# HGRN2 and mLSTM layer: decays in halves over two heads, the state's store on ScalarE, and two projections in another mLSTM turn

**Profiler page.** The page is one execution under the profiler, slowest core; times in us unless marked ns, Lnnn a source line. Parts: engine busy times, 40 slices in busy tenths (PEclk is TensorE's granted clock), DMA queues, the critical chain, the costliest instruction groups (busy, mean ns, idle before and its releaser), DMA issues.

```text
span 1189.3 us, 21143 instructions; the slowest of 8 cores (1181.7 to 1189.3 us)
## 1 busy us (share of the span) xinstructions
PE 905.6 (76%) x6698; PEld 511.9 (43%) x6698; DVE 639.6 (54%) x1294; ACT 450.3 (38%) x864; POOL 310.8 (26%) x440
## 2 busy tenths in 40 slices
PE   1176877586767786764569979997898799889997
PEld 1143644253444444442335444444444445444443
DVE  3263656546373737373415663566456646566655
ACT  2235343425142424240225542544354434532222
POOL 4131040504123232323331242124213322330000
PEclk9988978688888878875769987998799889989999
DMA  9994022140514141315232262225222535566843
GB/s 177 229 189 79 2 39 72 30 116 20 95 36 116 31 112 34 96 33 131 76 106 62 81 143 58 78 83 143 57 72 82 147 72 130 123 165 134 186 167 113
DMA packets 88344, 116.40 MB, mean 98 GB/s; under 512 B 7930, under 2 KB 69918, under 8 KB 87728
## 3 DMA queue, kind: packets, MB, share of 16 engines
q1 hardware_dynamic: 73776, 88.81, 26.0%
q0 software_dynamic: 14464, 26.24, 13.9%
HBM read 105.46 MB, written 35.81 MB: 119 GB/s over the span
## 4 chain that ended last, share of the span: by engine, by line
PE 53%; DVE 15%; DMA 11%; issue 9%; ACT 6%; POOL 5%; DVEq 0%; POOLq 0%; SPq 0%; ACTq 0%
DVE arena L707 4%; PE bD L517 3%; DMA arena<-xp 3%; DMA arena<-rsd 3%; PE bC L1871 3%; PE bA L517 3%; PE bD L1871 3%; PE bC L517 2%; PE bA L1871 2%; PE bB L1871 2%; PE bB L1224 2%; POOL mixT L1180 2%; PE bC L1224 2%; DMA mixT<-w_ada 2%; PE bD L1224 2%
## 5 line engine op out<-in xcount | busy, mean ns | idle before, releaser
L495 POOL TENSOR_TENSOR arena<-arena,rowmask_s 64x2048 bf16<-64x2048 bf16 x8 | 41.7, 5213 | 243.9 <-DVE arena L770 243.9
L1618 DVE SCALAR_TENSOR_TENSOR arena<-arena,gbc,bUT 128x512 f32<-128x512 f32 x64 | 47.5, 743 | 66.8 <-PE bUT L1338 66.7
L1606 DVE SCALAR_TENSOR_TENSOR arena<-arena,gbc,bUT 128x514 f32<-128x514 f32 x60 | 44.9, 748 | 63.4 <-PE bUT L1317 63.2
L682 ACT ACTIVATE arena<-arena 128x512 bf16<-128x512 f32 x32 | 20.2, 630 | 151.1 <-DVE arena L755 151.1
L707 DVE TENSOR_TENSOR_SCAN arena<-msk,arena 128x512 f32<-128x512 f32 (+1 forms) x40 | 62.2, 1604 | 11.3 <-ACT arena L639 11.3
L1180 POOL TENSOR_TENSOR mixT<-arena 128x512 bf16<-128x512 f32 (+1 forms) x40 | 38.7, 987 | 95.4 <-DVE arena L1738 95.4
L1494 ACT ACTIVATE arena<-arena 128x256 bf16<-128x256 f32 x64 | 26.5, 415 | 96.5 <-DVE arena L1611 96.5
L517 PE MATMUL bA<-hT,wbuf 128*128 128x512 bf16 (+1 forms) x208 | 48.1, 382 | 19.0 <-DVE mixT L918 13.2
L475 POOL TENSOR_TENSOR mixT<-mixT,arena 128x512 bf16<-128x512 bf16 (+1 forms) x40 | 39.0, 992 | 72.4 <-DMA arena<-rsd 72.3
L517 PE MATMUL bC<-hT,wbuf 128*128 128x512 bf16 (+1 forms) x200 | 43.0, 362 | 15.2 <-ACT arena L629 13.5
L517 PE MATMUL bD<-hT,wbuf 128*128 128x512 bf16 (+1 forms) x200 | 50.7, 404 | 5.0 <-DVE mixT L885 5.0
(11 more groups left out here) (482 smaller groups left out, 2314.4 us busy)
## 6 DMA issues: line engine op xcount, KB each, us to landing
arena<-sC SPq DMA_DIRECT2D x64, 256.0 KB, 2.8
oCs<-arena SPq DMA_DIRECT2D x64, 256.0 KB, 2.9
arena<-xp SPq DMA_DIRECT2D x16, 512.0 KB, 10.0
ohs<-arena SPq DMA_DIRECT2D x8, 1024.0 KB, 5.7
arena<-rsd SPq DMA_DIRECT2D x32, 256.0 KB, 4.7
wbuf<-xp SPq DMA_DIRECT2D x16, 512.0 KB, 4.5
wbuf<-w_h POOLq DMA_DIRECT2D x12, 512.0 KB, 8.0
mixT<-w_ada POOLq DMA_DIRECT2D x5, 1024.0 KB, 24.4
```

The source lines that it names most:

```text
L495: e.tensor_tensor(out=kexp, in0=kdtok2[m % 2][0:64, 0, :].unsqueeze(1).to_broadcast([64, 16, 128]), in1=rowmask.unsqueeze(2).to_broadcast( ...
L1606: e.scalar_tensor_tensor(out=Cst, in0=Cst, scalar=gbc[:, 4 * (j - 1) + i, hm:hm + 1], in1=U, op0=ALU.mult, op1=ALU.add)._wait_ge(s["mU_p"] ...
L1618: e.scalar_tensor_tensor(out=Cin[r % 3], in0=Cin[r % 3], scalar=gbc[:, 16 + b, hm:hm + 1], in1=bUT.rearrange("p (a b) -> p a b", a=2)[:, : ...
```

**Old kernel.**

- median of 3 runs: 1192.7 us (1191.5 to 1197.5)
- the profiled execution: 1190.9 us
- its span: 1189.3 us
- TensorE busy: 905.6 us (76%)
- VectorE busy: 639.6 us (54%)
- ScalarE busy: 450.3 us (38%)
- GpSimd busy: 310.8 us (26%)

**Task.**

```python
f = lb + (1.0 - lb) * sigmoid(hf);  logf = log(f)             # HGRN2, 8 heads of 128
G = cumsum(logf); k = 1 - f
A = (q * exp(G)) @ (k * exp(-G)).T, causal                    # within a chunk
o = A @ v + (q * exp(G)) @ S
S = exp(G_last) * S + (k * exp(G_last - G)).T @ v
y_h = head_rms(o) * silu(hz)
...
xc = silu(causal_conv4(mu) + b); q, k = blockdiag(xc); v = blockdiag(mu)   # mLSTM, 4 heads of 256
s = (q @ k.T) * D
h = (inter * (q @ C) + s @ v) / max(|den|, exp(-m))
C = dec * C + (wC * k).T @ v;  n = dec * n + sum(wC * k)
y_m = (head_rms(sigmoid(mo) * h) + skip * xc) * silu(mz)
out = x + gate * ([y_h, y_m] @ w_out)
```

**Change tried.**

1. **Start.** The load of x tile 8 waits for the fourth block of `w_ada`. The gate's part of `w_ada` is read by GpSimd after head 0's weights, into other buffers; its matmuls move from slot 2 to slot 8, their transposes from slot 4 to 11. Head 0's logarithm of half 0 and its first two scans move into the start.
2. **Decays.** The two halves run in different slots. Logarithm of half 0 and scans 0, 1 in slot 2; exp of half 0 with its `eGL` in slot 3, the negative exp and the logarithm of half 1 behind the square there; `kt` of half 0 and scans 2 to 4 in slot 4 behind the mask; exp, negative exp and `kt` of half 1 in slot 0 of the head itself, ahead of the next gates. The gate projections stand as groups 0, 1; 2; 3, 4. A tanh waits only for its own half's `kt`. GpSimd makes `kd` of half 0 ahead of `kexp` and that of half 1 behind the `Sin` decay, and `mixn` ahead of both.
3. **Rounds.** 0 and 1 stand in slot 0, behind the query projection and behind `kdT`; 2 and 3 in slot 1, around its first gate projection.
4. **Gated output.** `mix` of slot n - 2 stands ahead of the state's updates in slots 0 to 2 and behind them in 3 and 4, instead of at the end of the slot before.
5. **The prompt state's store** is issued by ScalarE behind its copy of the state; VectorE waits for it before the fourth update only, which is the one that writes the block stored.
6. **mLSTM.** The `mu` projections and the convolution of the first prompt group (j = 1) move into the head's sample turn (j = 0). SiLU of `mz` waits for one half of the output product for each of its own halves. The first key copy goes ahead of the last square. The state's rounding of unit j = 1 is GpSimd's first step in the turn.

```diff
+                if i == 8:
+                    e.wait_ge(s["ld_wa3"], 16)
...
-                if i == 11:
-                    for b in range(2):
-                        e.wait_ge(s["ada_p"], b + 1)
...
+        def pool_pro_gate(e):
+
+            e.dma_start(out=wgA, in_=w_ada_v[:, 0:6, 2048:3072]).then_inc(s["ld_wg0"], 16)
+            e.dma_start(out=wgB, in_=w_ada_v[:, 6:8, 2048:3072]).then_inc(s["ld_wg1"], 16)
...
-            for m in range(2, 5):
-                act_h_gates(e, m)
+            act_h_gates(e, 2)
+            e.wait_ge(s["xn"], 17)
+            act_h_ln(e, 0, 0)
+            act_h_gates(e, 3)
...
+            e.wait_ge(s["consts"], 8)
+            dve_h_scan(e, 0, 0)
+            dve_h_scan(e, 0, 1)
...
-            return [] if h == 7 or u > 2 else [5 * h + 5 + x for x in ((0, 1), (2, 3), (4,))[u]]
+            return [] if h == 7 or u > 2 else [5 * h + 5 + x for x in ((0, 1), (2,), (3, 4))[u]]
...
-                e.wait_ge(s["S_v"], 16 * (h + 1))
-                e.dma_start(out=ohp[h], in_=S4[:, 3, :]).then_inc(s["st_ohp"], 16)
...
-            pool_h_kd(e, 0)
+            pool_h_kd(e, 0, 0)
+            pool_h_kd(e, 0, 1)
             for h in range(8):
                 pool_h_w(e, h)
+                if h == 0:
+                    pool_pro_gate(e)
+                if h == 4:
+                    e.dma_start(out=wbd, in_=wbdd).then_inc(s["ld_wbd"], 16)
+                if h >= 2:
+                    pool_h_mixn(e, h - 2)
                 if h == 7:
                     pool_m_w(e)
-                if h >= 2:
-                    pool_h_mixn(e, h - 2)
+                if h < 7:
+                    pool_h_kd(e, h + 1, 0)
                 m = 5 * h + 4
                 e.wait_ge(s["kdt_v"], m + 1)
...
-                if h < 7:
-                    pool_h_kd(e, h + 1)
                 e.tensor_tensor(out=Sin, in0=Sin, in1=eGL2[h % 2][:, 16:32].unsqueeze(2).to_broadcast([128, 16, 128]),
                                 op=ALU.mult)._wait_ge(s["Sb_a"], m + 1).then_inc(s["Sdec_g"])
+                if h < 7:
+                    pool_h_kd(e, h + 1, 1)
...
-                if n == 2:
+                if n == 8:
                     pe_pro_gate(e)
                 pe_g(e, n)
-                if n == 4:
...
-                if n < NH:
-                    for j, m in enumerate(t_work(n)):
-                        pe_h_gates(e, m)
                 p = n - 1
                 ph, pu = p // 5, p % 5
-                if 2 <= n and pu == 0 and ph:
-                    for rnd in range(4):
-                        pe_h_round(e, ph - 1, rnd)
+                rounds = n >= 6 and u == 1
+                if rounds:
+                    pe_h_round(e, h - 1, 2)
+                if n < NH:
+                    for m in t_work(n):
+                        if m % 5 == 0:
+                            e.wait_ge(s["ld_wt%d" % (m // 5 % 2)], 16 * (m // 10 + 1))
+                        pe_h_proj(e, "hf", m, wt2[m // 5 % 2], 0).then_inc(s["gate_p"])
+                        if rounds:
+                            pe_h_round(e, h - 1, 3)
+                        pe_h_proj(e, "hz", m, wt2[m // 5 % 2], 1).then_inc(s["gate_p"])
+                if rounds and h >= 7:
+                    pe_h_round(e, h - 1, 3)
                 if 1 <= n <= NH and pu < 4:
                     e.wait_ge(s["kdt_v"], p + 1)
...
+                if n and u == 0:
+                    pe_h_round(e, h - 1, 0)
+                if n < NH:
...
+                if n and u == 0:
+                    pe_h_round(e, h - 1, 1)
...
-                e.wait_ge(s["kt_v"], 2 * h)
+                e.wait_ge(s["kt_v"], 2 * (h - 1) + half_of(u))
...
+            ins = e.activation(out=eGL2[h % 2][:, 8 * half:8 * half + 8], in_=Gt[:, 1024 * half:1024 * half + 1024].rearrange("p (c l) -> p c l", l=128)[:, :, 127], func=AF.Exp)
+            if half:
+                ins = e.activation(out=eGL2[h % 2][:, 16:32], in_=Gt[:, 2048:2112].rearrange("p (c l) -> p c l", l=4)[:, :, 3], func=AF.Exp)
+            ins.then_inc(s["eGL_a"])
+
+        def act_h_expn(e, h, half):
+            lo, hi = ((0, 1024), (1024, 2112))[half]
+            e.wait_ge(s["eGL_a"], 2 * h + half + 1)
             e.activation(out=Gt[:, lo:hi], in_=Gt[:, lo:hi], func=AF.Exp, scale=-1.0, bias=hbv[:, h, 3:4])._wait_ge(s["eg_a"], 2 * (2 * h + half) + 1).then_inc(s["eg_a"])
...
+                if n < NH and u == 0:
+                    act_h_exp(e, h, 1)
+                    act_h_expn(e, h, 1)
+                if n < NH and u == 2 and h < 7:
+                    act_h_ln(e, h + 1, 0)
...
+                    if pu == 3:
+                        e.dma_start(out=ohp[ph], in_=S4[:, 3, :]).then_inc(s["st_ohp"], 16)
...
                 if n < NH and u == 3 and h < 7:
-                    act_h_ln(e, h + 1)
-                if n < NH and u == 4 and h < 7:
                     act_h_exp(e, h + 1, 0)
...
-                if n < NH and u == 4:
-                    if h < 7:
-                        act_h_exp(e, h + 1, 1)
-                    if h:
-                        act_h_rstd(e, h - 1)
+                if n < NH and u == 3 and h < 7:
+                    act_h_expn(e, h + 1, 0)
+                    act_h_ln(e, h + 1, 1)
+                if n < NH and u == 4 and h:
+                    act_h_rstd(e, h - 1)
...
-                if 2 <= n and pu == 0 and ph:
-                    dve_h_states(e, ph - 1)
+                if 2 <= n and u < 3:
+                    dve_h_mix(e, n - 2)
+                if n >= 6 and u == 1:
+                    for rnd in range(1, 4):
+                        dve_h_states(e, h - 1, rnd)
+                if n < NH and u == 0:
+                    dve_h_kt(e, h, 1)
+                if n < NH and u == 2 and h < 7:
+                    dve_h_scan(e, h + 1, 0)
+                    dve_h_scan(e, h + 1, 1)
...
-                    if ph:
-                        e.wait_ge(s["st_ohp"], 16 * ph)
                     for i in range(4):
+                        if ph and pu == 0 and i == 3:
+                            e.wait_ge(s["st_ohp"], 16 * ph)
...
+                if 2 <= n <= NH + 1 and u >= 3:
+                    dve_h_mix(e, n - 2)
...
-                    if h < 7:
-                        for j in ((), (), (), (0, 1), (2, 3, 4))[u]:
-                            dve_h_scan(e, h + 1, j)
...
+                if n and u == 0:
+                    dve_h_states(e, h - 1, 0)
...
-                    if u == 4 and h < 7:
-                        dve_h_kt(e, h + 1)
+                    if sample and h < 7:
+                        dve_h_kt(e, h + 1, 0)
+                        for j in range(2, 5):
+                            dve_h_scan(e, h + 1, j)
...
+                if f < NM and f % 5 == 1:
+                    pool_m_round(e, f, 0)
+                if front and f % 5 == 0 and f:
+                    e.wait_ge(s["cv_p"], 2 * f)
+                    e.wait_ge(s["V_p"], banks_before(f))
...
-                    pe_m_wide(e, "mu", f, 0, 0).then_inc(s["mu_p"])
+                    if j != 1:
+                        pe_m_wide(e, "mu", f, 0, 0).then_inc(s["mu_p"])
                 if back:
                     pe_m_A(e, n)
-                if front:
+                if front and j != 1:
                     pe_m_wide(e, "mu", f, 1, 0).then_inc(s["mu_p"])
+                if front and sample:
+                    pe_m_wide(e, "mu", f + 1, 0, 0).then_inc(s["mu_p"])
                 if it == NM + 1:
...
+                if front and sample:
+                    pe_m_wide(e, "mu", f + 1, 1, 0).then_inc(s["mu_p"])
...
-                if front:
+                if front and j != 1:
                     pe_m_conv(e, f, 0)
                     pe_m_conv(e, f, 1)
...
+                if front and sample:
+                    pe_m_conv(e, f + 1, 0)
+                    pe_m_conv(e, f + 1, 1)
...
+                if front and sample:
+                    act_m_mu(e, f + 1, 0)
...
+                        if not sample and same_buffer(f) > 0:
+                            e.wait_ge(s["mix_g"], 2 * out_index(same_buffer(f)) + kc + 1)
+                        if sample and kc == 1:
+                            act_m_mu(e, f + 1, 1)
...
+                if front and sample:
+                    act_m_xc(e, f + 1)
...
+                if front:
+                    act_m_kp(e, f, 0)
                 if chunks:
                     act_m_sq(e, n, 3)
                 if front:
-                    act_m_kp(e, f, 0)
```

165 lines of the change are left out of this document (82 added, 83 removed).

**Predicted.** No engine is full; waits between engines, all costing time on TensorE, bound the kernel. Terms 18.5 + 30 + 5 (head 7) + 7 + 20 + 13 = 93.5; 1190.9 - 93.5 + 1.8 = 1099.2 us, range 1076 to 1129.

**Outcome.** Faster: a run takes 6.1% less time than it did.

The changed kernel takes **1120.9 us** (median of 3) against 1192.7: 71.8 us less, a ratio of 0.939 (95% interval 0.935 to 0.944). The forecast was 1099.2, the range 1076 to 1129. The direction and most of the size were right; 21.7 us of the 93.5 did not come. Which terms fell short is the question of the experiments.

A forecast was written before the change was run, and what follows sets the result against it.

The forecast's parts named there:

- store of the prompt's state: HGRN heads 3 and 7: ScalarE issuing the store early removes VectorE's waits before the update; 18.5 us (15 to 21).
- head boundaries, heads 1 to 6: Six HGRN head boundaries: earlier state copy, shorter gate-to-query chain and split rounds give 5 us each; 30 (12 to 45).
- start: Kernel start: reading the gate's part of w_ada later lets the last x tile land earlier; 7 us (2 to 9).
- mLSTM turn: Groups 1 to 3: projections and convolutions moved into the sample's turn save 6 us each, group 0 2; 20 (8 to 26).
- two small orders: Full mLSTM turns: earlier key copy and SiLU 0 cut TensorE's waits, 0.8 and 1.1 us eight times; 13 (6 to 16).
- (b): Head boundary, first gate projection to query projection: 14.2 us becomes 11.1, so 3.1 less.
- rival 1: Head boundaries: GpSimd holds the ports through two instructions and table loads bite; 28 us less gain, 1127 us; chance 0.15.
- (c): Head boundary, sample rounds: two stand beside a full projection, two still wait; gain 1.8 us, and 1 for the clock.
- (a): Head boundary, slot 3: two full scans leave the place ahead of the updates; state copy some 2.5 us earlier.
- (d): Head boundary, losses: slot 2's query projection waits about 1.4 us behind a logarithm and table loads; a slow projection costs 1.
- clock (3): HGRN periods: shorter waits spare the second low-clock spell, 1.7 us per slow projection; 24 us more gain, 1075; chance 0.10.
- slower case (4): HGRN heads: GpSimd's half-0 product, behind late norm products, delays every head, 14 us each; about 1200 us; chance 0.03.

The follow-up runs named there:

- the variant with the small spread: Changed kernel, with GpSimd spreading the sample keys of heads 1 to 7 for one sequence instead of sixteen: 1124.3 us, ratio 0.943.

**Why the prediction was right, and where it was not.**

| term | forecast | found |
|---|---|---|
| store of the prompt's state | 18.5 (15 to 21) | 14 by the run (3 to 14), 8 to 9 by the HGRN stage in its trace |
| head boundaries, heads 1 to 6 | 30 (12 to 45) | some 24, by the trace, 8 of them in waits that the prediction does not name |
| head 7 | 5 | 15.5 together with its part of the store (16.8 forecast) |
| start | 7 (2 to 9) | 4.3 to the first attention (6.2 on the average core) |
| mLSTM turn | 20 (8 to 26) | 8.8 by the run |
| two small orders | 13 (6 to 16) | 11.7 by the run |

(The found boundary is what the periods of heads 0 to 6 leave: 32.4 us, less 8.7 for head 3's wait on the store as the prediction counted it. The terms overlap: they can't be added up to the 71.8.)

**The store** was right in mechanism and sized too high, below its stated range. The waits are real and all gone, but the term took them for their price, and from one core. Head 3's wait of 9.71 us is that of core 3 alone; core 1 of the same execution, which ended at 1189.2 us against 1189.3, has this instead (VectorE's timeline):

```profile
317.92 0.29 DVE L752 COPY arena<-bUT 128x128 f32<-128x128 f32 x1 [1.57 <-DMA ohp<-arena]
```

Taking 8.7 us off core 3 would have shortened the kernel by 0.1. Head 7's wait is on every core, 11.3 to 14.9 us. But there, too, the store's place was not the only cause: SyncE's broadcast reads ran beside 1.5 MB of mLSTM weights, issued ahead of the norm products. With the store back on SyncE and those loads behind the products, as the change has them, it is 4.89, and head 7 takes 28.1 us instead of 27.6. So most of head 7's 15.5 us came with other parts of the change; the order of the weights' loads is the likely one, which no run tests alone. What I did not see either is that the wait would spread over more heads once these are shorter; that costs nothing where the store is early. The 2 us taken off for the sample state's reload did not come. In head 7 the reload landed late, since the mLSTM weights were being read beside it, but ScalarE waited only 0.6 us for it.

**The head boundary, (b), the chain from gate to query.** This is the step that failed: 11.1 us forecast, 13.75 found. It took "the order seen at 404.90, where the instruction already queued got through", and priced the scans at 2.2 and 0.3 with only GpSimd's product (1.89) between them. The scans waited for the spread of the keys as well. The row cited for the order does not carry it: what got through before 404.90 was the second full scan, while the short scan, the instruction priced at 0.3, is recorded with 3.62 in that very row. I had the held scan as rival 1 with a chance of 0.15 and too dear in sum, since the boundary had other gains (and with seven boundaries where the term has six). By the Trainium skill, SBUF — State Buffer, "Who interferes with whom", whoever issues first holds the shared pair of ports for a whole instruction. On the whole instruction held, 2.85 and 3.62 beside GpSimd against 1.20 and 0.27 without it agree, and that should have weighed more. On who goes first the rows do not all agree: twice the later one went first, the second scan in the earlier trace rows and GpSimd's decay in the variant with the small spread. The remedy in the same rows, ordering GpSimd behind the scans, gave 27.6 us.

**(c), the rounds,** was wrong as a step: 2.8 a boundary forecast, none measured. It counted waits that change places as waits that go (3.5 us in one piece, 3.0 apart). **(a), the state copy**, was right in direction: TensorE's wait at 369.69 is 1.54 shorter than at the earlier trace rows, where 2.5 were forecast for the copy. **(d)** was right: the wait at slot 2's query projection is 1.45 (1.4 forecast), behind two table loads and a logarithm:

```profile
407.43 1.28 ACT L667 ACT_TABLE_LOAD   x1
408.73 1.24 ACT L667 ACTIVATE arena<-arena 128x1024 f32<-128x1024 f32 x1
409.99 1.28 ACT L657 ACT_TABLE_LOAD   x1
411.28 0.69 ACT L657 ACTIVATE arena<-bD,arena 128x512 f32<-128x512 f32 x1
```

Each instruction starts where the one before ends (407.43 + 1.28 = 408.71), so here, too, no drain of 1.38 us beside a table load shows, which the Trainium skill gives in ScalarE: Activation LUTs, "What ACT_TABLE_LOAD costs".

**The start** came out at 4.3 instead of 7 at the first attention, 6.2 on the average core. The last x tile landed at 70.2 (68 forecast, 74.2 before). Heads 0 and 1 hold 8.4 us of shorter waits for the mLSTM gates' preparation, which no term counted. No run tests the start.

**The mLSTM turn** was the second term that failed. The first prompt group's turn was to gain 6.5 net of a 2.6 us wait (the pieces named add up to 6.4). The wait is 3.3 and drags a slow projection behind it (3.49). From the last small transposes of a sample turn to the first `mu` projection behind the prompt group's turn it is 18.6 us against 23.7 before, but the small orders have a share in this: averaged over the eight cores it is 18.9 in the changed kernel and 21.1 with the move alone undone, so the move gives the turn 2.2. The sample's turn, charged with 0.5, did get longer, from transposes to transposes 23.4, 28.1 and 25.9 us where it was 22.4, 21.4 and 21.5 (24.2 against 22.1 on the average core). That is not the move's doing: with the move undone it averages 24.0, with the two small orders undone 22.2. With these orders comes the shorter distance between the weights' load and the state's store, 0.8 us, which is there with the move undone and gone with the orders undone. The 28.1 us are also the length that the prediction had named as a sign against it.

**The two small orders** came out at 11.7 of 13, by two errors that nearly cancel: the full turns gave more, 17.8 us, and the sample turns, which the prediction left out, took some 5 back. So the agreement is in part luck, as it is in the whole sum with the 8.4 us of waits that no term named.

Of the rivals, the port (1) came true in mechanism. The clock (3) did not give its 24 us: the mean is 0.91 in a head period, but the boundary shown still has its three slow projections (3.45, 3.39, 3.60). The slower case (4) had no place: GpSimd waited 19 us for the product of half 0, with its norm products long done.

**What to carry to other kernels.**

Before a chain is costed by adding durations, look which other engine has work queued at that moment: VectorE's scans and products here and GpSimd's products were done one after the other, and the order in which they got in decided who was on the critical path. Where GpSimd's result is due later than VectorE's, one more semaphore wait on GpSimd can be worth more than a single part of a rewrite (27.6 us here). Before a wait is priced, see whether the other cores have it: the time is that of the slowest. And where TensorE did several small matmuls with an engine's answer between them, moving them apart did not shorten the chain; a large matmul that needs nothing, put in front of the one that waits, hid half of the wait.

**What was not expected of the hardware.**

A GpSimd instruction cut from 4.51 to 1.31 us gave nothing, because the next one of 3.60 moved up and VectorE's scan of 0.27 us waited that out (3.98). And a 256 KB store issued 0.8 us behind a 1 MB load held the next read for up to 13.4 us, 9.3 in the median of 24, where 1.8 us behind it the median was 8.1.
